# Other token segments for the merge of a hybrid recurrent layer, and its segment loads issued earlier

### Which function is being tuned?

```python
z = einsum('btd,de->bte', u, w_in)         # D_MODEL = 1024; the gates m_lru, m_gdn are 1024 columns each
...
p_lru = einsum('bte,ed->btd', lru_out, w_br_lru)
p_gdn = einsum('bte,ed->btd', gdn_out, w_br_gdn)
merged = sigmoid(m_lru) * p_lru + sigmoid(m_gdn) * p_gdn
y = einsum('btd,de->bte', merged, w_out)
x_new = x + rms_norm(y, norm_post)
```

### What does the change do?

The merge's segments become 512, 512, 512, 384 and 256 tokens. The output tiles of a segment are those that lie in it (4, 4, 4, 3, 2), still computed after the odd chunks of the next segment; after the last segment two tiles follow instead of one. The load of segment `s` + 2 now stands ahead of the store of the first tile of segment `s`. The branches before the merge keep their old segments. Buffers, their number and size, and the order of the matmuls within a chunk are unchanged.

```diff
--- before.py
+++ after.py
@@ -96,6 +96,22 @@
 
 def group_seg(r):
     return r // 5, r % 5
+
+
+MSEGS = [(0, 512), (512, 1024), (1024, 1536), (1536, 1920), (1920, 2176)]
+MTILES = [range(c0 // 128, c1 // 128) for c0, c1 in MSEGS]
+
+
+def merge_seg(i):
+
+    return next(s for s in range(5) if i in MTILES[s])
+
+
+def outs_at(s, c):
+
+    if s == 5:
+        return list(MTILES[4])
+    return [i for i in MTILES[s - 1] if s and c % 2 and i - MTILES[s - 1][0] == c // 2]
 
 
 class Kernel:
@@ -926,7 +942,7 @@
         self.ring_n = 0
         self.bank_of = {}
         for s in range(5):
-            c0, c1, nch = SEGS[s]
+            c0, c1 = MSEGS[s]
             n = c1 - c0
             gl = self.d_gl[s % 2]
             for c in range(8):
@@ -946,19 +962,21 @@
                     self.pe_state(e, c)
                     if c == 7:
                         self.pe_state(e, 8)
-                if s and c % 2:
-                    self.pe_out(e, 4 * (s - 1) + c // 2)
-        self.pe_out(e, 16)
+                for i in outs_at(s, c):
+                    self.pe_out(e, i)
+        for i in outs_at(5, 0):
+            self.pe_out(e, i)
 
     def pe_out(self, e, i):
-        s = i // 4
+        s = merge_seg(i)
+        o = i - MTILES[s][0]
         e.wait_ge(self.mg_ok.s, self.mg_ok[(s, 7)])
         e.wait_ge(self.d_wout.s, self.d_wout[0])
         for hf in range(2):
             b = self.pe_free_bank(e, (self.yc_ok, (i, hf)))
             self.bank_of[(i, hf)] = b
             for k in range(KC):
-                ins = e.matmul(self.bank(b), lhsT=self.mgd[s % 2][:, k, (i % 4) * 128:(i % 4 + 1) * 128],
+                ins = e.matmul(self.bank(b), lhsT=self.mgd[s % 2][:, k, o * 128:(o + 1) * 128],
                                rhs=self.wout16[:, k, hf * 512:(hf + 1) * 512], start=(k == 0), stop=(k == KC - 1))
             ins.then_inc(*self.py_ok.up((i, hf)))
 
@@ -1368,7 +1386,7 @@
 
     def act_merge(self, e):
         for s in range(5):
-            n = SEGS[s][1] - SEGS[s][0]
+            n = MSEGS[s][1] - MSEGS[s][0]
             for c in range(8):
                 for j in range(2):
                     i = 8 * s + c
@@ -1377,9 +1395,10 @@
                         e.wait_ge(self.mg_ok.s, self.mg_ok[self.M[i - 2]])
                     e.activation(out=self.ms[j][i % 2][:, 0:n], in_=self.bank(self.bank_of[(s, c, 2 + j)])[:, 0:n], func=AF.Tanh,
                                  scale=0.5).then_inc(*self.ms_ok.up((s, c, j)))
-                if s and c % 2:
-                    self.act_out(e, 4 * (s - 1) + c // 2)
-        self.act_out(e, 16)
+                for i in outs_at(s, c):
+                    self.act_out(e, i)
+        for i in outs_at(5, 0):
+            self.act_out(e, i)
 
     def act_out(self, e, i):
         t, b = self.act_step, i % 2
@@ -1832,9 +1851,10 @@
                     self.dve_state(e, c)
                     if c == 7:
                         self.dve_state(e, 8)
-                if s and c % 2:
-                    self.dve_out(e, 4 * (s - 1) + c // 2)
-        self.dve_out(e, 16)
+                for i in outs_at(s, c):
+                    self.dve_out(e, i)
+        for i in outs_at(5, 0):
+            self.dve_out(e, i)
 
     def dve_out(self, e, i):
         y = self.yt[i % 2][:]
@@ -2195,18 +2215,19 @@
 
     def pool_merge(self, e):
         for s in range(5):
-            n = SEGS[s][1] - SEGS[s][0]
+            n = MSEGS[s][1] - MSEGS[s][0]
             for c in range(8):
                 i = 8 * s + c
                 if s >= 2 and c == 0:
-                    e.wait_ge(self.py_ok.s, self.py_ok[(4 * (s - 2) + 3, 1)])
+                    e.wait_ge(self.py_ok.s, self.py_ok[(MTILES[s - 2][-1], 1)])
                 for j in range(2):
                     e.wait_ge(self.mt_ok.s, self.mt_ok[(s, c, j)])
                 e.tensor_tensor(out=self.mgd[s % 2][:, c, 0:n], in0=self.ms[0][i % 2][:, 0:n], in1=self.ms[1][i % 2][:, 0:n],
                                 op=ALU.add).then_inc(*self.mg_ok.up((s, c)))
-                if s and c % 2:
-                    self.pool_y(e, 4 * (s - 1) + c // 2)
-        self.pool_y(e, 16)
+                for i in outs_at(s, c):
+                    self.pool_y(e, i)
+        for i in outs_at(5, 0):
+            self.pool_y(e, i)
 
     def pool_y(self, e, i):
         b = i % 2
@@ -2363,9 +2384,10 @@
         for i in range(2):
             e.dma_start(out=self.xr[i][:], in_=self.xsrc(i)).then_inc(*self.d_xr[i].up(i))
         for i in range(NT):
-            if i % 4 == 0 and 2 <= i // 4 + 1 < 5:
-                e.wait_ge(self.mp_ok.s, self.mp_ok[(i // 4 - 1, 7, 1)])
-                self.sp_gl(e, i // 4 + 1)
+            s = merge_seg(i)
+            if i == MTILES[s][0] and s + 2 < 5:
+                e.wait_ge(self.mp_ok.s, self.mp_ok[(s, 7, 1)])
+                self.sp_gl(e, s + 2)
             b = i % 2
             e.wait_ge(self.yo_ok.s, self.yo_ok[i])
             e.dma_start(out=self.ydst(i), in_=self.yt[b][:]).then_inc(*self.d_y[b].up(i))
```

### What did one profiled run look like?

The page is one execution under the profiler, slowest core; times in us unless marked ns, Lnnn a source line. Parts: engine busy times, 40 slices in busy tenths (PEclk is TensorE's granted clock), DMA queues, the critical chain, the costliest instruction groups (busy, mean ns, idle before and its releaser), DMA issues.

```text
span 1429.9 us, 28821 instructions; the slowest of 8 cores (1412.8 to 1429.9 us)
## 1 busy us (share of the span) xinstructions
PE 1073.3 (75%) x7250; PEld 609.4 (43%) x7379; DVE 875.5 (61%) x1826; ACT 859.5 (60%) x1640; POOL 767.8 (54%) x999
## 2 busy tenths in 40 slices
PE   3556788887877767687687878764869995969954
PEld 2343444444444434354444535433735442424442
DVE  3556989899999658788687898852513221211212
ACT  4735888788888757677576787775011242432434
POOL 3324787778778658668576877754411221322213
PEclk9668999999999789999898999986579997988977
DMA  9511433525234225325322621362366212131122
GB/s 213 143 27 30 72 61 45 84 48 87 43 66 77 45 60 92 68 31 102 83 68 61 109 55 36 87 127 76 102 232 222 78 59 88 59 113 35 60 74 89
DMA packets 90287, 118.19 MB, mean 83 GB/s; under 512 B 10665, under 2 KB 63017, under 8 KB 88850
## 3 DMA queue, kind: packets, MB, share of 16 engines
q1 hardware_dynamic: 78098, 92.71, 23.9%
q0 software_dynamic: 12032, 23.63, 11.9%
HBM read 112.16 MB, written 38.27 MB: 105 GB/s over the span
## 4 chain that ended last, share of the span: by engine, by line
PE 42%; issue 15%; DVE 12%; ACT 12%; POOL 8%; DMA 7%; SPq 1%; POOLq 1%; DVEq 0%; ACTq 0%; another core or an unknown queue 0%
PE ps L943 16%; PE ps L552 4%; PE ps L961 4%; PE ps L559 4%; DVE s_cv L1548 3%; DMA s_s<-sgS 3%; DVE s_rw L1649 2%; DMA s_xt<-xp 2%; DMA s_gx<-go_scratch 2%; PE ps L701 2%; PE ps L692 1%; PE ps L874 1%; ACT s_yT L1209 1%; ACT L1249 1%; POOL s_lo L2170 1%
## 5 line engine op out<-in xcount | busy, mean ns | idle before, releaser
L1548 DVE SCALAR_TENSOR_TENSOR s_cv<-ps,s_vecs,s_cv 128x509 f32<-128x509 f32 (+2 forms) x288 | 212.9, 739 | 20.1 <-ACT s_cv L1085 17.6
L552 PE MATMUL ps<-s_xn,s_gw 128*128 128x512 bf16 x482 | 138.9, 411 | 42.6 <-DVE s_zc L1554 24.9
L1829 DVE SCALAR_TENSOR_TENSOR s_ms<-s_ms,ps 128x512 f32<-128x512 f32 (+1 forms) x80 | 47.9, 607 | 188.3 <-PE ps L943 181.2
L1209 ACT CAST s_yT<-ps 128x512 bf16<-128x512 f32 x192 | 111.9, 583 | 83.5 <-PE ps L701 81.6
L1649 DVE TENSOR_TENSOR s_rw<-ps,s_p2I 128x512 bf16<-128x512 f32 x196 | 134.0, 683 | 44.4 <-PE ps L692 43.9
L2205 POOL TENSOR_TENSOR s_mgd<-s_ms 128x512 bf16<-128x512 f32 (+1 forms) x40 | 44.0, 1104 | 190.2 <-DVE s_ms L1829 190.2
L559 PE MATMUL ps<-s_xn,s_gw 128*128 128x512 bf16 x492 | 136.3, 400 | 1.6 <-issue 0.2
L943 PE MATMUL ps<-s_xn,s_mw 128*128 128x512 bf16 (+1 forms) x626 | 125.8, 353 | 12.6 <-DMA s_mw<-mw_scratch 11.8
L1378 ACT ACTIVATE s_ms<-ps 128x512 f32<-128x512 f32 (+1 forms) x80 | 40.4, 533 | 151.0 <-PE ps L943 150.8
L943 PE MATMUL ps<-s_lx,s_mw 128*128 128x512 bf16 (+1 forms) x315 | 69.1, 363 | 45.8 <-DMA s_gx<-go_scratch 45.4
L692 PE MATMUL ps<-s_nA,s_yT 128*128 128x128 bf16 x768 | 76.5, 224 | 31.4 <-ACT s_yT L1209 26.2
(11 more groups left out here) (319 smaller groups left out, 2935.8 us busy)
## 6 DMA issues: line engine op xcount, KB each, us to landing
s_Gr<-row_scratch SPq DMA_DIRECT2D x34, 256.0 KB, 4.2
s_Er<-row_scratch SPq DMA_DIRECT2D x34, 256.0 KB, 5.8
s_xt<-xp SPq DMA_DIRECT2D x16, 512.0 KB, 10.1
s_gw<-winr POOLq DMA_DIRECT2D x32, 256.0 KB, 7.5
s_mw<-mw_scratch SPq DMA_DIRECT2D x8, 1024.0 KB, 5.9
s_xr<-xp SPq DMA_DIRECT2D x16, 512.0 KB, 4.2
yp<-s_yt SPq DMA_DIRECT2D x16, 512.0 KB, 2.9
s_s<-sgS SPq DMA_DIRECT2D x24, 256.0 KB, 8.1
```

Source lines behind the costliest of these rows:

```text
L552: e.matmul(self.bank(b), lhsT=self.gw[h % 2][j][:, k, :], rhs=self.xn[:, k, s * 512:s * 512 + 512], start=(k == 0), stop=False)
L1209: e.copy(out=self.pick(self.yT, self.yTS, q)[:], in_=self.bank(3).rearrange(G3, t=128)).then_inc(*self.y_ok.up((q, k)))
L1548: ins = e.scalar_tensor_tensor(out=out[:, sh:512], in0=z[:, 0:512 - sh], scalar=w, in1=out[:, sh:512], op0=ALU.mult, op1=ALU.add)
```

### What were the times without the change?

| | |
|---|---|
| time, median of 3 runs | 1437.49 us |
| the three runs | 1429.79, 1437.49, 1444.34 us |
| span of the profiled execution, slowest core (core 6) | 1429.9 us (cores: 1412.8 to 1429.9) |
| own time of that execution | no separate figure; the shortest run, 1429.79 us, is the one that its span matches |
| median span and clock, die 0 / die 1 | 1420.9 us, 0.895 / 1421.2 us, 0.901 |
| busy over the span: PE, DVE, ACT, POOL | 75%, 61%, 60%, 54% |
| merge | from 1047.8 us to the end |

### Did it help?

Run time went down by 3.9%.

The changed kernel takes 1377.5 us (median of 4 runs, 1376.99 to 1379.75) against 1436.5 us for the kernel before (median of 4 runs): a ratio of 0.961, 95% interval 0.958 to 0.964, 59 us less. Here and in the table of the experiments a time is the median of those executions in which no die ran at a lower granted clock than in the others. The profiled execution has a span of 1375.3 us on its slowest core (core 7), with a mean granted clock of 0.907.

The account below looks back on a forecast made before the run. PE was taken to bound the merge; segments of 69.1, 55.3 and 38.0 us, a 2.2 us wait and a 21.8 us tail from 1182.4 gave a 1368.8 us span, 61 us less, hence 1377 us, range 1368 to 1389.

Parts of the forecast that it names:

- The bound: In the merge, PE sets the time: a chunk is 6.91 us and an output tile 3.45 us.
- All 45.4 us of load waits go: PE's waits for the loads of segments 2, 3 and 4, 45.4 us in all, were expected to vanish.
- The slow restarts go: First eight matmuls behind a load wait took 3.57 us instead of 1.89; about 7 us over three waits goes.
- The last segment: With 256 tokens, 6.9 us of PE work covers ScalarE's chain of about 5.3 us; three waits, 6.5 us, go.
- The sum: Merge from 1182.4 us: segments 69.1, 55.3 and 38.0, wait 2.2, giving 1347.0; plus 21.8 makes 1368.8 us.
- The new wait: Ahead of tile 15, whose `mgd` must be complete: about 2.2 us, with GpSimd's addition of 2.35 us in the way.
- The term that was short: Merge's end: from the start of the two last tiles to the end, 21.8 us as before.
- The total: Whole kernel: span 1368.8 against 1429.9 us, 61 us less; from the median 1437.5 that gives 1377 us.
- The rival: Longer unbroken PE stretch: 1.2 instead of 2.4 GHz for about 75 us, making 1452 us; chance of slower 0.02.

### Why the prediction held, and the one term that was short

The main cause of the 59 us is the place of three loads in SyncE's order. Before, the loads of segments 2, 3 and 4 stood behind the store of the preceding segment's last tile, which had to pass ScalarE, VectorE and GpSimd first; TensorE, the engine that bounds the merge, stood still 45.4 us for them and then ran slowly for a few microseconds each time. With the loads alone moved, and the old segments kept, the kernel took 1384.6 us against 1433.8, a gain of 49.2 us. With the segments alone changed it took 1428.5 us, a gain of 5.3 us. Both together gave 1436.5 - 1377.5 = 59.0 us, 4.5 us more than the two parts. Part of that rest shows in the traces: with the loads early and the old segments TensorE waits for ScalarE four times in the last segment (7.8 us) and not three times (6.5 us), because the first of these waits is no longer hidden by the one for the load, and the new segments take all four away. How the remainder divides is not shown.

Point by point:

- **The bound.** That TensorE sets the merge's time, with 3.45 us for 16 matmuls of 512 columns, was right. The changed kernel's chain of waits runs on TensorE without a break from 1186 to 1349 us.
- **All 45.4 us of load waits go.** Right. The load of segment 2 is issued at 1120.8 us and needed at 1189.67. The prediction gave it some 55 us of room; it has 69, since the four output tiles between lie in that stretch too. It needs little of it: with the loads issued only one store earlier than before the change, a single wait was left, 0.48 us on the slowest core and 0.42 to 1.57 us over all eight.
- **The slow restarts go.** The prediction took off about 7 us for slow matmuls behind the three waits. Right: the first `lx` matmuls of segment 2 took 1.89 us instead of 3.57, and segments 2 and 3 ran at the pace of the sum below. With the late loads put back into the new segments they returned: a granted clock of 0.50 to 0.52 behind two of the waits, so the lower of its two levels.
- **The last segment.** The prediction had the three waits for ScalarE go. Right: 256 tokens give 6.9 us of matmuls between two output tiles, more than ScalarE's 5.3 us, and its waits went. With segments of 512 and 128 and early loads, there were four, 7.8 us in all. The Trainium skill, in ScalarE: Activation LUTs, section What ACT_TABLE_LOAD costs, gives about 1283 ns for the load itself; the trace agrees with 1.28 us, twice in each of those chains (1.28 us of it ahead of the root, 1.28 us ahead of the next tanh).
- **The sum.** The prediction had 69.1, 55.3 and 38.0 us for segments 2, 3 and 4; measured were 69.1, 55.4 and 38.5.
- **The new wait.** The prediction put a new wait of 2.2 us ahead of tile 15, for GpSimd's residual addition of 2.35 us. The size was about right, 2.4 measured, but the reason given accounts for only 0.66 us of it. With that addition moved out of the way 1.75 us remained: the last product on VectorE, the last addition on GpSimd and the hand-overs, which nothing covers as the last segment's own output tiles follow at once.
- **The term that was short.** "As before from the start of the two last tiles to the end, 21.8 us" measured 1375.3 - 1351.6 = 23.7. The 32 matmuls of those tiles took 8.75 us where the profiled core of before had a row of 6.85. The prediction put a wait ahead of them without asking what the clock would do behind it, though the trace of before had 15 such matmuls at 5.08 us, not 3.4, behind a wait of 2.16. The 21.8 us was the lower of two values, read on one core: in the kernel before the tail took 21.8 to 22.1 us on four cores and 23.5 to 23.7 us on the other four, in the changed kernel 21.8 to 22.1 us on six cores and 23.6 and 23.7 us on two, of which one was the slowest.
- **The total.** Aligned at the start of segment 2 (1182.4 before, 1186.2 after) the span came to 1371.5 us against 1368.8 forecast: 1.9 us by the tail, 0.2 by the wait, 0.5 by segment 4, 0.1 by segment 3. The forecast gain was 61 us, the measured one 59.0. That the time of 1377.5 us lies so close to the forecast 1377 is in part luck: the forecast took its gain off a median of three runs, 1437.5, which a fourth run brought to 1436.5.
- **The rival.** The prediction's way to end slower was a lower clock for some 75 us of the longer unbroken stretch. It did not appear: from 1187 to 1255 us the granted clock was 1.00 on all eight cores.

The rule of the Trainium skill in DMA: Bandwidth & Descriptors, section Rules for kernel authors, to issue a DMA early, compute, and wait on its semaphore late, is borne out here: with the three loads issued earlier, TensorE's 45.4 us of waiting for them went. In this trace early is decided by what stands ahead of the DMA in its queue. In the kernel before SyncE was free to issue the load of segment 2 at 1117 us, and the last matmul on its buffer had ended at 1111.8; it was issued at 1191.3.

### What carries over to other kernels?

When the bounding engine waits for a transfer, split the wait into the transfer and the time until it was issued, and follow the issuing queue back: a load that stands behind a store inherits the whole chain of the store, and moving it ahead of one such store may be all that is needed. A short last piece of work that takes over the output work of a long one starves the bounding engine, so size the pieces by the work that rides between them. Price a new short wait of TensorE with the slower matmuls that can follow it, not by its length alone, and read such a price on all eight cores.

### What did the runs show of the hardware?

- A short stop of TensorE has two prices. In every kernel here the 32 matmuls of the last two tiles stand behind one, and they took either 6.85 to 7.07 us or 8.38 to 8.75 us. The longer time stood on 4 of 8 cores in the kernel before (behind waits of 1.95 to 2.16 us), on 7 of 8 with the loads alone moved (1.95 to 2.32 us), on 2 of 8 in the changed kernel, on 8 of 8 with its segments and the late loads, on 6 of 8 with the loads one tile up (2.4 to 2.6 us in all three), and on 0 of 8 with GpSimd's residual addition moved (1.75 to 1.97 us). Waits of the same length, with the same instructions behind them, are in both groups, so the price of such a stop is 0 or about 1.7 us, and a single core's row doesn't tell which. What decides between the two is not shown. This stretch of the changed kernel on core 7, and the dense one before it (columns: busy time of each engine, granted clock, DMA share, GB/s):

```profile
core 7: us, PE busy (x) PEld busy (x) DVE busy (x) ACT busy (x) POOL busy (x), PEclk, DMA share, GB/s
...
1311.00:1349.00 38.00, 38.00 (x303) 29.36 (x301) 10.65 (x19) 25.39 (x47) 12.66 (x10) 1.00 0.26 84
...
1353.00:1357.00 4.00, 4.00 (x13) 1.53 (x12) 0.00 (x0) 0.61 (x2) 0.00 (x0) 0.61 0.21 81
1357.00:1361.00 4.00, 3.34 (x16) 1.31 (x14) 0.22 (x1) 3.73 (x7) 0.00 (x0) 1.00 0.00 0
```

- The moved loads were hardly slower under matmuls than while TensorE stood still. The `gx` load of segment 2 took 9.4 to 10.8 us from issue to landing over the eight cores of the changed kernel, 9.1 to 9.5 us with the loads one tile up, and 9.0 to 9.7 us in the kernel before; that of segment 3, with 384 tokens, took 7.9 to 8.2 us early and 7.7 to 8.4 us late. The loads of segments 0 and 1, issued before 1102 us, took 9.9 to 15.6 us whatever the kernel. So a median over all loads of a kernel (12.8 us for the three full ones after, 10.1 us for the four before) says nothing of the moved ones: the loads of segments 0 and 1 raise it.
